# x through SyncE's queue, the first weights through GpSimd's, in a decoder layer on 8 cores

### Which function is being tuned?

```python
def layer(x):                                   # x: (8, 2048, 1024) float32
    h = x + 0.5 * swiglu_1(rmsnorm(x))          # D_FF = 2816
    u = rmsnorm(h)
    hg, att, gate_hg, gate_att = split(u @ w_in)
    merged = sigmoid(gate_hg) * (hgrn2(hg) @ w_branch_hg) \
           + sigmoid(gate_att) * (dilated_attention(att) @ w_branch_att)
    h = h + merged @ w_out
    h = h + 0.5 * swiglu_2(rmsnorm(h))
    return rmsnorm(h)                           # final norm
def swiglu(x, w_gate_up, w_down):
    a, b = split(x @ w_gate_up)
    return (silu(a) * b) @ w_down
```

### What was edited?

All ten transfers of x are issued by SyncE, and no longer by GpSimd. GpSimd issues the first three gate and up weight tiles (each after a wait) and a constant. x of tiles 1 to 3 waits for the end of x's fourth piece, or of the first or second weight tile. The engine that squares each block of x is another (`SQ0`), and all five order tables are made anew; only their beginnings are shown, and they differ in the later stages too.

```diff
-SQ0 = ("a", "d", "p", "a", "d", "a", "p", "a")
+SQ0 = ("p", "a", "d", "a", "p", "a", "d", "a")
 ORDER_PE = """
-a8 f4 a f5 a7 f10 a4 f4 a4 f3 a4 f6 a4 f240 b f2 b f2 ...
+a8 f13 a16 f10 a4 f2 a4 f252 b2 f2 b f b f6 ...
 ORDER_ACT = """
-a8 f a4 f2 a3 f a f a4 f a2 f a2 f21 02 f60 ...
+a8 f3 a12 f a2 f a f2 a f21 02 f60 ...
 ORDER_DVE = """
-02 a2 x8 a2 f x8 a f2 a f a f x6 a x2 f2 x8 f147 ...
+02 a2 x8 a f3 a2 x4 a x4 a x4 f a f x4 f2 x8 f148 ...
 ORDER_POOL = """
-l14 a8 F3 f F5 f F6 h2 ...
+l a2 l2 a5 l a F3 f F5 f F6 h2 ...
 ORDER_SP = """
-0 y3 o2 y o10 w4 k10
+0 l10 y3 o2 y o10 w4 k10
 ...
     def gpsimd_streams(pool):
-        def load_x():
-            for tt in range(4):
-                for i, lo, hi in xpieces(tt):
-                    h.dma_start(out=hTs[0][:, tt, lo:hi, :], in_=xT_d[tt, :, lo * 512:hi * 512]).then_inc(s["x%d" % i], 16)
-                    yield
-                for j in ((0,), (1, 2), (), ())[tt]:
-                    h.dma_start(out=wgu[0][j][:], in_=wgu_d[0][j]).then_inc(s["wgu0_%d" % j], 16)
-                    yield
+        def first_gate_weights():
+            for j in range(3):
+                pool.wait_ge(*((s["x1"], 16), (s["x1"], 16), (s["wgu0_0"], 16))[j])
+                h.dma_start(out=wgu[0][j][:], in_=wgu_d[0][j]).then_inc(s["wgu0_%d" % j], 16)
+                yield
+            pool.wait_ge(s["x9"], 16)
             h.dma_start(out=cstb[:], in_=cst_d).then_inc(s["cst"], 16)
             yield
 ...
     def sync_streams(sp):
+        def load_x():
+            for tt in range(4):
+                for i, lo, hi in xpieces(tt):
+                    if tt:
+                        sp.wait_ge(s[{4: "x3", 5: "wgu0_0"}.get(i, "wgu0_1")], 16)
+                    h.dma_start(out=hTs[0][:, tt, lo:hi, :], in_=xT_d[tt, :, lo * 512:hi * 512]).then_inc(s["x%d" % i], 16)
+                    yield
```

More of the change, by code:

```diff
@@ L30 @@
 ORDER_PE = """
[L31 to L40, removed]
@@ L41 @@
-A8 u3 A4 u2 A2 u A4 u A4 u2 A8 B96 w6 c w2 c w2 c w2 c w2 c w3 c w5 c2 w6 c2 w5 c2 w3 c2 g c g c w8 c2 w4 c2 g w2 c
-w2 c2 g w2 c w2 g w6 c2 w2 c2 g c g c g c2 g243 d4 g7 d4 g4 d g5 d g d2 g6 d3 g4 d g2 d8
+a8 f13 a16 f10 a4 f2 a4 f252 b2 f2 b f b f6 b f b2 f b f4 b3 f b f2 p2 f5 b3 p2 b p4 v2 s2 q v2 q v2 p v2 p s v s q2
+s2 v q s q s p2 v2 s2 q s2 v2 s3 q s p2 q s2 q p2 q s2 q v2 s4 q2 p2 q2 p2 q2 s2 q v2 s2 q v s3 q s q v p2 s2 q p2 q
+v2 u q2 v2 p2 s2 q p2 s3 u2 s v2 q s2 u2 q u q p2 v2 s p2 s3 u2 s q2 s v q v q u s2 q s q p v2 p u q2 u s4 p2 s q2 s2
@@ new lines @@
+p2 v2 s2 p s2 p s v2 u s v2 p v2 p s2 v p v p q2 s v2 q s4 q p2 v2 s p q2 p q2 s2 u v2 s2 q s q s2 u s p2 s2 p2 v2 s2
+v2 s3 u2 s q2 p2 s2 u p2 s2 v2 s3 q v q s v p2 s2 v s2 p2 s3 v s q2 s2 u p2 v2 s2 q s2 q p s u s q2 s2 q2 v s2 u q s
+q v q u2 q s2 p q s q v2 s2 q2 s u2 q2 s4 q s u2 q5 u q2 u2 q2 A u q2 u2 q u q2 u q4 u3 q u q4 A2 q u2 q A6 u2 q2 A2
+u A u A u A q6 u3 q2 u A4 q u q5 u q2 u3 q2 A u q u q2 u q2 u q A u3 A3 u q3 u2 q u q u q3 u q2 u q3 u2 q4 u2 q4 u q2
+u q2 u q u3 q A3 q3 A u q2 u3 q11 u q2 u3 q3 u3 q3 u3 q4 u q5 A q6 u3 q2 u q u q2 u q u2 q3 u q3 u3 q2 u q4 u3 q2 u
@@ L43 @@
+q3 u3 q2 u q3 u3 q5 u q2 u2 q3 u2 q A2 u3 q4 u q2 u3 q u q3 u2 q4 A u q3 u3 A2 q u q5 A3 q6 u3 q u q u q5 u3 q5 u q3
+u3 q2 u q3 u3 q u q4 u2 q2 u2 q3 u A u2 A3 u A2 u A4 u2 A u A18 u3 A u A13 u3 A u A16 B6 u2 B90 w5 c w2 c w3 c w2 c
+w2 c w4 c2 w3 c w5 c2 w3 c2 w3 c2 w4 c2 g w7 c2 w c w4 c2 g w6 c2 w8 c w2 g2 c2 g c2 g6 c2 g c g c g232 d g2 d g4 d2
+g7 d4 g4 d g6 d3 g8 d4 g4 d8
 """
 ORDER_ACT = """
-a8 f a4 f2 a3 f a f a4 f a2 f a2 f21 02 f60 b37 p4 b p b p b p5 v2 p2 v p3 q p v3 s p s2 q v3 q p3 v2 s q s2 v p4 q
@@ L46 @@
[L46 to L50, removed]
@@ L51 @@
-u q u2 q u q u q u2 q u2 q2 u2 q2 u2 q u2 q u2 q t2 u2 t2 u2 q t q t2 u2 q u2 q t u2 q A q2 t2 q t q u2 q t q t q t3
-A q u A u q2 u2 q u q u q2 u2 q u2 q u2 q3 u4 q2 u4 q2 u2 q2 A u2 A2 u2 A u2 A u A3 u A3 u2 A2 t u t A u A u2 A2 u2
-A3 t5 B2 t9 B30 c18 g c10 g c4 g c6 g c g2 c g82 d50
+a8 f3 a12 f a2 f a f2 a f21 02 f60 b31 p4 b6 p2 b p b2 p4 v p2 v p v q p4 q v2 s v q s2 p3 v4 s q s2 p4 q v2 q s p v
+p2 v q p4 q s2 v q v q p s p2 s2 q p4 v q p3 v u2 q p4 s3 u p v q p2 v2 q u p4 v3 s u q s2 p3 q v3 q u2 v p4 q v s2 p
@@ new lines @@
+s p2 v p4 v q s u v p3 v s2 p4 v3 q v2 p3 v q s p4 v2 s q s v q u v3 p2 s p s2 p4 q u v u2 s p3 s2 p4 v u q v s u p2
+s2 p q p4 s3 p v p v2 p q p v2 p3 s q s2 p v q p2 u2 q u q u v3 q s3 q u v3 q u2 q s3 q u q u2 q3 u3 q u3 t q t2 q u2
+q t u2 q t2 u t2 q2 A u2 A t A u3 A q2 t A u2 q2 t6 u2 q2 A q2 u2 q u2 q3 u4 A u2 q2 A u2 q u2 q3 u q u2 q u q u2 q4
+u4 q2 t4 u2 q2 u2 q t3 q t q A q2 u2 q u4 q t u2 q2 t u2 q u q2 u t2 q t3 q2 t q2 u2 q2 u2 q2 u q u2 q u q u2 q2 u2 q
+u2 q u2 q2 u2 q u2 q3 u2 q u2 q u2 q t2 u2 t2 u2 q t q t3 u3 q2 u3 q A q2 t3 u2 t q u q u t3 q t A q A q3 u2 q2 u2 q3
@@ L54 @@
+u2 q2 u q u3 q2 u2 q u2 q u q u2 q u q u q u A u2 A2 u2 A u2 A4 u2 A t3 A2 u A2 u A u2 t A3 u2 A2 u2 A t8 B2 t4 B30
+c25 g c9 g3 c2 g c2 g2 c2 g81 d50
 """
 ORDER_DVE = """
-02 a2 x8 a2 f x8 a f2 a f a f x6 a x2 f2 x8 f147 p3 f10 y f y2 f y5 f6 y3 f3 y f y f y f y2 f y8 f4 s f p5 y8 p s3 p4
-v o s4 v p s3 v s2 p3 s2 p s2 o s v s4 p s2 p s v s p3 s7 p s p s p3 s5 p5 v p s p s p s p s p v s5 v s2 p2 s p s v p
-u2 p s4 v s5 u2 p u p3 u s p s4 u s4 p v s5 p v p2 u2 p u v s4 p7 s p s v p s3 u s3 u s u p u p s2 v s2 p s p u s4 p
@@ L59 @@
[L59 to L62, removed]
+02 a2 x8 a f3 a2 x4 a x4 a x4 f a f x4 f2 x8 f148 p f p2 f11 y6 f4 y2 f2 y3 f2 y f y3 f y9 f5 p f p3 f s p y8 p3 s3
@@ new lines @@
+p2 v o s2 p s2 p v p2 s5 v s4 p s5 p v s4 p4 o p s2 v s3 p s p s2 p s p s5 p4 u2 p v s4 p u p u p s u p u p u v s4 u
+s2 u s p v s u2 p3 s5 p v s u2 s u s2 u p4 s p v s7 p s p3 u p s v s4 p v p3 s4 p v p4 s2 v s3 u s4 u2 p s2 v s3 p u
+s4 p3 u p u2 s3 u s6 p5 v s8 p4 s p v s7 u2 p4 s v s4 u s3 u4 v p s5 u v s2 u s u3 s2 u12 t u4 t u3 t2 u A u3 A2 u3 A
+u3 t u3 t A t u A t u19 A u24 t A u6 t2 A u14 t4 u t u45 t u4 t u10 A t2 u2 t u2 t3 A2 u38 A u2 A2 u5 A u A5 u2 t u2
+A2 u A2 u A u4 t A3 u2 A3 t4 u2 B4 t2 B60 w13 z w z3 w2 z4 w4 z3 w2 z5 w2 g w8 z8 g6 z8 g157 k g k g2 k2 g k g k g k8
@@ L63 @@
+g2 k2 g9 k4 g5 k4 g3 k4 g3 k12
 """
 ORDER_POOL = """
-l14 a8 F3 f F5 f F6 h2 F f F4 h6 b15 o3 b p2 s6 o p s3 p s4 p o p s4 p o s4 p s4 p s4 o p s4 p o s4 p o s4 p s4 p s4
-o p s8 p o s3 o A2 o2 A o7 A o13 A o2 A2 B2 A w B2 w B4 G6 g G4 g G7 g G5 d16
+l a2 l2 a5 l a F3 f F5 f F6 h2 F f F4 h6 b16 p o3 p s3 p s3 o s3 p o s4 p2 s4 p s4 p s4 p s4 p o3 s4 p o s4 p s4 p s4
+p s4 o p s5 p o s6 A2 o4 A o5 A o13 A o3 A3 B4 w2 B4 G6 g G4 g G7 g G5 d16
 """
 ORDER_SP = """
-0 y3 o2 y o10 w4 k10
+0 l10 y3 o2 y o10 w4 k10
@@ L1354, in load_out @@
                 yield
-        return {"l": load_x(), "a": norm0_squares(), "F": ffn_gate_weights(0), "f": ffn_down_weights(0), "b": norm_pairs1(), "h": load_hg(),
+        return {"l": first_gate_weights(), "a": norm0_squares(), "F": ffn_gate_weights(0), "f": ffn_down_weights(0), "b": norm_pairs1(), "h": load_hg(),
                 "p": hg_proj(), "s": hg_state(), "o": load_att(), "A": load_merge_a(), "B": load_merge_b(), "w": load_out(),
@@ L1396, in store @@
                     yield
-        return {"0": setup(), "y": park(), "o": load_bias(), "w": unpark(), "k": store()}
+        return {"0": setup(), "l": load_x(), "y": park(), "o": load_bias(), "w": unpark(), "k": store()}
     def stores_landed(sp):
```

### Where does the old version spend its time?

How to read it: one execution, slowest core, us unless ns; L and a number is a source line. 1 busy time by engine, 2 the same in 40 slices (tenths; PEclk the granted TensorE clock), 3 DMA queues, 4 the chain that set the end, 5 groups by cost and what they waited for, 6 DMA issues and landing times.

```text
span 1688.7 us, 26591 instructions; the slowest of 8 cores (1684.2 to 1688.7 us)
## 1 busy us (share of the span) xinstructions
PE 1632.9 (97%) x9356; PEld 799.8 (47%) x9356; DVE 752.5 (45%) x1227; ACT 608.7 (36%) x1024; POOL 178.4 (11%) x283
## 2 busy tenths in 40 slices
PE   6999999999989999899999999899999999999997
PEld 2444444444434545456565664344444444444444
DVE  4414213311475576764556564554542421331137
ACT  4310110011346666666575754522431011001133
POOL 3100100100231222200000000100010010001012
PEclk9999999999989999999999999999999999999999
DMA  8430421155151001022122112543025032105105
GB/s 241 59 60 13 69 38 25 28 94 91 43 163 32 14 7 20 8 51 42 32 49 44 33 24 48 114 142 88 1 39 80 13 51 47 34 1 88 26 3 198
DMA packets 29600, 95.23 MB, mean 56 GB/s; under 512 B 3232, under 2 KB 5408, under 8 KB 26912
## 3 DMA queue, kind: packets, MB, share of 16 engines
q0 software_dynamic: 23472, 65.19, 22.5%
q1 hardware_dynamic: 6000, 28.34, 4.5%
HBM read 133.52 MB, written 16.78 MB: 89 GB/s over the span
## 4 chain that ended last, share of the span: by engine, by line
PE 92%; ACT 3%; DVE 2%; issue 2%; DMA 1%; POOL 1%; DVEq 0%; ACTq 0%; POOLq 0%
PE bank L388 18%; PE bank L361 18%; PE bank L349 17%; PE bank L511 9%; PE bank L525 5%; PE bank L410 5%; PE bank L596 3%; PE bank L642 3%; PE bank L617 3%; PE bank L580 2%; PE bank L439 2%; PE bank L604 2%; PE bank L628 2%; PE bank L561 1%; DMA s_hT<-xT 1%
## 5 line engine op out<-in xcount | busy, mean ns | idle before, releaser
L349 PE MATMUL bank<-s_xnT,s_wgu 128*128 128x512 bf16 x1408 | 335.6, 380 | 3.0 <-DVE s_xnT L977 2.6
L361 PE MATMUL bank<-s_xnT,s_wgu 128*128 128x512 bf16 x1408 | 332.6, 379 | 0.0
L999 DVE TENSOR_TENSOR s_actT<-s_sg,bank 128x512 bf16<-128x512 f32 x176 | 120.7, 687 | 455.3 <-PE bank L361 441.8
L715 ACT ACTIVATE s_sg<-bank 128x512 f32<-128x512 f32 x176 | 105.1, 597 | 605.9 <-PE bank L349 603.1
L388 PE MATMUL bank<-s_actT,s_wd 128*128 128x512 bf16 (+1 forms) x1472 | 307.9, 370 | 0.5 <-DVE s_hT L1021 0.5
L388 PEld LDWEIGHTS bank<-s_actT,s_wd 128*128 128x128 bf16 x1472 | 143.9, 98 | 161.3 <-issue 1.3
L349 PEld LDWEIGHTS bank<-s_xnT,s_wgu 128*128 128x128 bf16 x1408 | 137.7, 98 | 172.8 <-issue 8.2
L361 PEld LDWEIGHTS bank<-s_xnT,s_wgu 128*128 128x128 bf16 x1408 | 137.7, 98 | 165.8
L1021 DVE SCALAR_TENSOR_TENSOR s_hT<-bank,s_hT 128x512 f32<-128x512 f32 (+1 forms) x200 | 132.5, 669 | 141.1 <-PE bank L388 140.9
L511 PE MATMUL bank<-s_xnT,s_watt 128*128 128x512 bf16 x768 | 183.1, 379 | 2.7 <-ACT s_kR L824 1.9
L1153 DVE TENSOR_TENSOR s_tmp<-bank,s_bias 128x512 f32<-128x512 f32 (+1 forms) x200 | 101.0, 552 | 56.3 <-PE bank L561 37.7
(11 more groups left out here) (142 smaller groups left out, 1392.4 us busy)
## 6 DMA issues: line engine op xcount, KB each, us to landing
s_wgu<-wgu POOLq DMA_DIRECT2D x44, 512.0 KB, 6.1
s_wd<-wd POOLq DMA_DIRECT2D x44, 256.0 KB, 11.5
s_watt<-watt POOLq DMA_DIRECT2D x36, 256.0 KB, 3.6
hsp<-s_hT SPq DMA_DIRECT2D x4, 2048.0 KB, 7.6
s_hT<-hsp SPq DMA_DIRECT2D x4, 2048.0 KB, 9.7
s_hT<-xT POOLq DMA_DIRECT2D x6, 1024.0 KB, 27.2
outT<-s_hT SPq DMA_DIRECT2D x6, 1024.0 KB, 3.9
s_whg<-whg POOLq DMA_DIRECT2D x8, 512.0 KB, 14.6
```

The source lines that it names most:

```text
L349: i = h.matmul(banks[gb][:], lhsT=w[:, kc * 128:(kc + 1) * 128], rhs=xnT[:, kc, tsl(tt)], start=kc == 0, stop=kc == 7)
L361: i = h.matmul(banks[ub][:], lhsT=w[:, (8 + kc) * 128:(9 + kc) * 128], rhs=xnT[:, kc, tsl(tt)], start=kc == 0, stop=kc == 7)
L715: h.activation(out=sg[f][n % 2][:], in_=banks[n % 2][:], func=AF.Silu).then_inc(s["silu%d" % f], 1)
L999: h.tensor_tensor(out=actT[f][:, j - FFN_GROUPS[gi][0], tsl(tt)], in0=sg[f][n % 2][:], in1=banks[2 + n % 2][:], op=ALU.mult).then_inc(s["h ...
```

### What were the times without the change?

| | before |
|---|---|
| median of 3 runs | 1689.33 us |
| the profiled execution, its time | 1690.19 us |
| its span on the slowest core (core 5) | 1688.7 us |
| spans of the 8 cores | 1684.2 to 1688.7 us |
| TensorE (PE) matmuls busy | 1632.9 us, 97% of the span |
| VectorE (DVE), ScalarE (ACT), GpSimd (POOL) busy | 752.5, 608.7, 178.4 us |
| chain that ended last | PE 92%, ACT 3%, DVE 2% |
| longest wait of PE | 10.7 us, at its first matmul |

### What was expected?

It took TensorE as the bound in the first 60 us, the only part acted on: 4 us won at the first gate, 5 us lost at the second tile, so +1 us, 1690 us, 8 times in 10 between 1684 and 1695.5.

### What happened to the run time?

The kernel needs nearly the same time, 0.28% more.

The changed kernel takes 1694.19 us (median; lowest run 1692.68 us) against 1689.5 us before: a ratio of 1.0028 with a 95% interval of 1.0018 to 1.0039. It is slower by about 4.7 us. The profiled execution of it took 1694.19 us, with a span of 1692.7 us on its slowest core (core 5 again); the eight spans are 1689.3 to 1692.7 us. Some executions were disturbed on one half of the chip and are left out of all ratios, and of the medians of the experiments.

A forecast was written before the change was run, and what follows sets the result against it.

The forecast's parts named there:

- late weights and x: Second token tile: weights and x share transfers, third weight tile late, TensorE waits some 4 us more, 1694 us; slower: chance 0.26.
- the chain and the first gate move about 4 us ahead: First token tile: x lands near 10.5 us, so sum, logarithm, exponential, multiplies and first gate product come earlier, to 15 us.
- It loses about 5 us there: Second token tile: its chain, some 10.3 us, is exposed after the first tile's products, with 5.2 us of matmuls to do.
- The ScalarE part: Second token tile's exposed chain: 2.5 us of ScalarE work.
- the pace of the multiplies: Second token tile's exposed chain: 5.4 us of multiplies; in the first tile, eight VectorE multiplies of 0.67 us each.
- the third and fourth tiles: First norm, after the second token tile: the third and fourth token tiles are ready in time.
- The sums: Second token tile's exposed chain: 1.7 us of sums on TensorE.
- small stalls either way, by an estimated 2 us: Outside the start: the new order tables move small stalls in either direction, by an estimated 2 us.

### Why the prediction held in its range and was wrong in its sum

It forecast 1690 us, no change beyond 0.2%, as 4 us won at the first gate product and 5 us lost at the second token tile; the measured time is 0.28% up (1694.19 us). That lies inside the stated range, 1684 to 1695.5 us, near its upper end, but the outcome, slower by over 0.2%, had the smallest of the three chances, 0.26 (the interval of the ratio reaches down to 1.0018). The 1694 us that the prediction gives for late weights and x is the measured time by luck: the loads added 0.5 us to what the order cost.

Below, a unit is the gate and up product of one weight tile with one token tile; the first 12 units are those of the first three weight tiles, and how late the 12th comes is the lag of the start.

**The main cause.** The change made the kernel slower by 4.7 us (ratio 1.0028, 1.0018 to 1.0039) because the new order of the first norm leaves TensorE short of work between 35 and 47 us. With x and the first weights loaded by GpSimd as before and only the new tables and square engines kept, the kernel still took 1693.45 us (ratio 1.0023); with the beginning of the tables and the square engines put back as well, it took 1687.15 us (0.9984). The two differ by 6.3 us, in the order of the first norm and in which engine squares which block; these two were not taken apart, and that it is the order is read from the trace. The mechanism is the one that the prediction named: three weight units are run ahead of the second tile's sums, so the second tile's table load, logarithm, exponential and multiplies find no product to run beside.

**The gain that did not come: "the chain and the first gate move about 4 us ahead".** They moved 0.7 us, from 19.04 to 18.34 us, on the profiled core, and not at all in the median over the eight cores (17.9 us before, 18.0 us changed). The prediction took the 7.6 us of a 2 MB store through SyncE's queue as the time of x's first 2 MB, and so 10.5 us for its landing. Measured as the median over the cores the last quarter landed at 12.2 us, before at 13.3 us, and the first at 7.9 us, before at 8.4 us. The start is slow whichever queue carries x: the rates of the first slices (1.5 us each) of the changed kernel's DMA view are

```profile
DMA  0197999729998999999999999999501600000000
GB/s 0 19 41 139 300 270 350 295 22 175 254 216 216 232 164 243 240 246 229 202 314 360 279 300 289 306 322 388 240 5 27 104 0 0 0 0 0 0 0 0
```

that is, the DMA engines are shown as busy from 3 us on and move 41 and 139 GB/s until 6 us; before it was 44 and 177 GB/s. A store in mid-kernel was no measure for that. Of the 1.1 us that x did gain, the new square engines took a part: on the profiled core the square that opens the sum waited on GpSimd behind a weight transfer, from 8.7 us, when its block had landed, to 11.28 us, and the sums began at 12.48 us, before at 10.69 us. With the new loads, but the square engines and the beginning of the tables as before, the first gate product came at 17.7 and 17.0 us in two runs (medians over the cores). The Trainium skill says on its page "DMA: Bandwidth & Descriptors", section "Issuing engines are not separate DMA queues", that transfers of all issuing engines run on the same 16 DMA engines, and that issuing from several saves only the issue time. The trace agrees in so far as the gain was small: the fourth piece was issued 0.4 us earlier (2.92 us, before 3.33 us) and landed 1.1 us earlier. In the kernel before, a weight tile and more of x had been issued right behind it; whether that is the other 0.7 us is not shown.

**The term that was too small: "It loses about 5 us there".** From the end of the third unit to the end of the second tile's first gate product the prediction counted 10.3 us, and the trace of the profiled core has 12.2 us (35.12 to 47.31 us), with 5.2 us of work in them: 7.0 us lost. The ScalarE part was right (2.6 us from 38.11 to 40.69 us against 2.5 us), and so was the pace of the multiplies; the third and fourth tiles were ready in time, as it said. The sums were not right: the eight of them took from 35.12 us to about 38.0 us instead of 1.7 us, since the squares of the last four blocks ran only after the first four sums. The trace names the ring of four buffers that the squares are written to in turn (GpSimd waited 10.9 us for one). But with eight buffers the kernel took 1694.6 to 1697.5 us, and the eight sums took the same 2.85 us: behind the ring the squares are held by the order on ScalarE and VectorE too.

**What the prediction did not have: the clock.** In this stretch TensorE's granted clock fell. The windows of the changed kernel on the profiled core, in which the third figure from the end is the granted clock:

```profile
18.80:25.60 6.80, 6.16 (x13) 1.64 (x14) 4.69 (x8) 2.52 (x4) 1.55 (x1) 0.50 1.00 219
39.30:46.10 6.80, 4.71 (x11) 1.42 (x12) 5.30 (x9) 4.22 (x8) 3.20 (x3) 0.50 0.53 201
```

0.50 is 1.2 GHz. All eight cores have the second of these drops, between 37 and 49 us, after TensorE had run only sums with gaps between them. With the loads of before and the new order all eight have it as well; in the kernel before, and with loads and order both put back, no core has one between 25 and 490 us. The first drop stands on two cores only, and on one in the kernel before, so it is no part of a lag that all cores have. What a drop costs is seen in single products: eight matmuls back to back took 1.89 us at full clock, 3.03 us in the first drop (the row at 23.33 us) and 2.40 us where a gate product lay partly in the second (45.08 us). So the loss feeds itself a little, by some 0.5 us here: the stretch without products was followed by the lower clock, and the next product was slower. The Trainium skill, "TensorE: Matmul & The Clock Gate", section "What's actually happening", says that the throttled state is the default and that activity releases it; the trace agrees, with 1.00 from 54 us on where TensorE is busy for 16.00 of 16 us.

**The rival that was named, late weights and x in the second tile, has a real price, but not on top.** With the order of before and the new later tables, the 12th unit came 3.5 us later with the new loads than with the old ones (74.0 against 70.5 us), since the second half of the second tile landed at 28.5 us instead of 22.9 us. In the changed kernel the loads add only 0.5 us to the lag of the order alone (78.0 against 77.5 us), less than the cores of one kernel differ among themselves: x that comes late is not missed where TensorE does not ask for it until 35 us. The waits for weights are seen (0.41 and 1.30 us before the second and third weight tile), yet 1.3 us of such waiting is there with the loads of before too.

**The term that was right in size: "small stalls either way, by an estimated 2 us".** The new tables of the later stages alone made the kernel faster by 2.7 us (0.9984, 0.9974 to 0.9995); the prediction had not said which way. In the changed kernel the lag shrinks from 7.4 us at the end of the first feed-forward block's products to 5.8 us at the sums of the second norm and 4.4 us where attention's part is merged. Both rows here are windows of the profiled cores, first before, then changed:

```profile
480.00:510.00 30.00, 23.39 (x94) 9.70 (x92) 20.97 (x35) 11.93 (x21) 8.34 (x8) 0.83 0.80 253
```

```profile
480.00:510.00 30.00, 24.65 (x113) 10.66 (x111) 24.10 (x37) 14.66 (x25) 10.55 (x10) 1.00 0.52 180
510.00:514.00 4.00, 4.00 (x18) 2.00 (x17) 2.03 (x7) 0.69 (x2) 0.00 (x0) 0.57 1.06 412
```

The two stretches do not hold quite the same work, as the changed kernel is behind; what they show is that it does more matmuls in it, 113 against 94. The clock does not stay up: the changed kernel's drop comes just behind the window, in the second row, and is shorter (3.4 us on this core, before 10.2 us).

The sum, then: 7.4 us lost by 78 us and 3.4 us given back, +4.0 us at the end of the trace and +4.7 us in the medians, where the prediction had 4 won and 5 lost, +1 us. The mechanism of the loss was right and its size too small; the gain that should have paid for it was not there.

### What carries over to other kernels?

When a table of order is remade for another arrival of the data, look at what runs beside the longest chain of small steps (here sum, table load, logarithm, exponential, multiplies), not at which work is ready first: here the beginning that ran two weight units beside that chain was 6.3 us faster than the one that ran them ahead of it. Transfers that one queue delivered in the order of need lost that order here when they were split over two queues; SyncE's waits only chose which of the two came late (x's second tile 6 us later with them, the first weight tile 6 us later without, with GpSimd's own waits kept in both). And tables made anew as a whole should be tested in parts: here the late part won 2.7 us, and the early part together with the new loads lost 7.0 us (1694.19 against 1687.15 us).

### What was not expected of the hardware?

In the changed kernel the DMA engines are shown as 90% busy in the slice from 3 to 4.5 us and move 41 GB/s in it, against 300 GB/s three microseconds later; the rates of before, through the other queue, are much the same; the first transfer took 7.1 us from issue to landing on the profiled core although only 0.5 MB had to come. Where x's fifth piece waits for the end of the fourth, the transfers have a hole: 22 GB/s in the slice from 12 to 13.5 us, between 295 and 175 GB/s. Whether the slow start is the memory, the engines or eight cores starting together was not tried.
